# Storing the distance bias once for every query and reading it back in query order

## What was changed

GpSimd stores each head's row 128 times, once for every query, and reads it back from element 127 on with a pitch of 398 elements between partitions, into `bias` itself. The second transfer is issued after the zeroing of the key buffers. The reversed identity, its 12 products and the 12 copies from PSUM are gone; VectorE waits for the transfer ahead of the attention loop.

```diff
-    ("ident", P), ..., ("mean32", P), ("flip", P), ("before", P), ("ones", P),
+    ("ident", P), ..., ("mean32", P), ("before", P), ("ones", P),
...
-                if l == 0:
-                    pe.wait_ge(bias_loaded, 16)
-                    for h in range(N_BIAS):
-                        key = ("bias", h)
-                        o = open_job(key)
-                        close(pe.matmul(o[:, 0:T], const("flip"), bias_rev[:, h, :], start=True, stop=True), key)
...
-                if l == 0:
-                    for h in range(0, N_BIAS, 2):
-                        o = full(act, ("bias", h))
-                        drain(nc.scalar.copy(bias[:, h, :], o[:, 0:T]), ("bias", h))
...
-                    for h in range(1, N_BIAS, 2):
-                        o = full(dve, ("bias", h))
-                        drain(V.tensor_copy(bias[:, h, :], o[:, 0:T]), ("bias", h))
-                    for h in range(N_BIAS):
-                        drained(dve, ("bias", h))
+                    dve.wait_ge(bias_loaded, 16)
...
             drained(pool, ("dist",))
-            pool.dma_start(dist_dram, dist[0:N_BIAS, :]).then_inc(dist_stored, 16)
-            pool.wait_ge(dist_stored, 16)
-            pool.dma_start(bias_rev, bass.AP(tensor=dist_dram.tensor, offset=0,
-                                             ap=[[1, P], [N_DIST, N_BIAS], [1, T]])).then_inc(bias_loaded, 16)
-            pool.wait_ge(bias_loaded, 16)
+            full(pool, ("z", 0, "qa1"))
+            pool.dma_start(dist_dram, dist[0:N_BIAS, :].unsqueeze(1).to_broadcast([N_BIAS, P, N_DIST])).then_inc(
+                dist_stored, 16)
...
                 G.memset(probs_t[:, :, META * P:META * P + P], 0.0).then_inc(zeros_set, 1)
+                if l == 0:
+                    pool.wait_ge(dist_stored, 16)
+                    pool.dma_start(bias[:, :, :], bass.AP(tensor=dist_dram.tensor, offset=P - 1,
+                                                          ap=[[N_DIST - 1, P], [P * N_DIST, N_BIAS],
+                                                              [1, T]])).then_inc(bias_loaded, 16)
...
-    dist_dram = nc.dram_tensor("dist_scratch", (N_BIAS, N_DIST), F32, kind="Internal").ap()
+    dist_dram = nc.dram_tensor("dist_scratch", (N_BIAS, P, N_DIST), F32, kind="Internal").ap()
```

More of the change, by code:

```diff
@@ L101 @@
 N_CONST = _columns(CONST_COLS, [
-    ("ident", P), ("mean_d", P), ("eps", 1), ("mean64", P), ("mean32", P), ("flip", P), ("before", P), ("ones", P),
+    ("ident", P), ("mean_d", P), ("eps", 1), ("mean64", P), ("mean32", P), ("before", P), ("ones", P),
     ("dup", 2 * P), ("iota", CAP), ("iota8", N_EXPERTS), ("inv_count", 2 * T)])
@@ L247, in plan_banks @@
         add(("kd", l, 1))
-        if l == 0:
-            for h in range(N_BIAS):
-                add(("bias", h))
         for n, s, c, o, v, fin, tr in unit_steps(l):
@@ L423, in build @@
         probs_t = work[:, (SCORE_SLOTS + PROB_SLOTS) * T:].rearrange("p (s t) -> p s t", s=2)
-        bias_rev = work[:, 0:N_BIAS * T].rearrange("p (h t) -> p h t", h=N_BIAS)
         rstd = sb("rstd", [P, 2, T])
@@ L1989, in shape_constants @@
     put("mean32", (i[:, None] // B_QK == i[None] // B_QK) / B_QK)
-    put("flip", np.eye(P)[::-1])
     put("before", i[:, None] < i[None])
```

## What the kernel has to compute

```python
n = qpos[:, None] - kpos[None, :]
bias = table_b[t5_bucket(jnp.maximum(n, 0))]          # 32 buckets, 12 heads
s = s + jnp.transpose(bias, (2, 0, 1))[None, :, None]
s = jnp.where((n >= 0) & ..., s, NEG)
p = jax.nn.softmax(s, axis=-1)
```

## Where the time went without the edit

| | |
|---|---|
| time, median of 3 | 1565.35 us (1564.52 to 1566.3) |
| profiled execution, own time | 1564.12 us |
| its span | 1562.4 us |
| TensorE busy | 1483.8 us, 95% of the span |
| VectorE, ScalarE, GpSimd busy | 1194.7, 1009.9, 63.8 us |
| chain of waits, share by engine | PE 87%, DVE 6%, issue 3%, ACT 2%, DMA 1% |
| bias products (L939) in the chain, between 30 and 125 us | 5.8% |

### One profiled run, no edit

One profiled execution on the slowest core, in us unless ns is written; L12 is line 12 of the kernel. 1 busy time (PEld: TensorE's weight loads), 2 busy tenths in 40 slices (PEclk: granted clock), 3 DMA queues, 4 the chain that ended last, 5 costly groups with the idle time before them and its releaser, 6 DMA issues.

```text
span 1562.4 us, 23535 instructions
## 1 busy us (share of the span) xinstructions
PE 1483.8 (95%) x8124; PEld 1277.8 (82%) x8124; DVE 1194.7 (76%) x1517; ACT 1009.9 (65%) x1339; POOL 63.8 (4%) x81
## 2 busy tenths in 40 slices
PE   6998899999898899999999999999999999999994
PEld 5987799999887778888888888888888888887883
DVE  5756455444767488989988989889988988898984
ACT  4345344433445367877777777878778778877782
POOL 0150000000122000000000000000000000000001
PEclk9998999999998999999999999999999999999997
DMA  9520255545321499999999999999999999999942
GB/s 310 170 63 1 81 167 185 174 160 179 109 82 55 154 352 373 365 344 372 370 339 377 371 332 381 370 330 381 375 333 383 358 367 354 364 377 336 367 163 95
DMA packets 209321, 422.56 MB, mean 270 GB/s; under 512 B 6688, under 2 KB 63192, under 8 KB 209256
## 3 DMA queue, kind: packets, MB, share of 16 engines
q1 hardware_dynamic: 206544, 412.18, 74.6%
q0 software_dynamic: 2160, 7.98, 1.4%
q10 hardware_dynamic: 552, 1.53, 0.3%
HBM read 416.41 MB, written 5.26 MB: 270 GB/s over the span
## 4 chain that ended last, share of the span: by engine, by line
PE 87%; DVE 6%; issue 3%; ACT 2%; DMA 1%; POOLq 0%; DVEq 0%; POOL 0%; SPq 0%; ACTq 0%
PE bank L1144 13%; PE bank L1142 13%; PE bank L1143 13%; PE bank L1169 6%; PE bank L1171 6%; PE bank L1170 6%; PE bank L755 5%; PE bank L754 5%; PE bank L753 5%; PE bank L1102 2%; PE bank L1154 1%; PE bank L900 1%; PE bank L976 1%; PE bank L979 1%; PE bank L978 1%
## 5 line engine op out<-in xcount | busy, mean ns | idle before, releaser
L1729 DVE TENSOR_TENSOR w_lo<-ring,w_hi 128x1024 fp32r<-128x1024 f32 x672 | 797.5, 1222 | 115.1 <-ACT w_hi L1407 102.5
L1407 ACT CAST w_hi<-ring 128x1024 fp32r<-128x1024 f32 x672 | 699.5, 1053 | 194.1 <-PE bank L1171 99.5
L1142 PE MATMUL bank<-w_hi,te_hi 128*128 128x512 f32 x896 | 353.4, 394 | 1.7 <-DVE arena L1776 1.7
L1144 PE MATMUL bank<-w_hi,te_lo 128*128 128x512 f32 x896 | 349.9, 391 | 0.0
L1143 PE MATMUL bank<-w_lo,te_hi 128*128 128x512 f32 x896 | 349.0, 390 | 0.0
L1500 DVE TENSOR_TENSOR t_lo<-ring,t_hi 128x1024 fp32r<-128x1024 f32 (+1 forms) x103 | 121.8, 1202 | 106.5 <-ACT t_hi L1235 106.4
L1144 PEld LDWEIGHTS bank<-w_hi,te_lo 128*128 128x128 f32 x896 | 168.2, 188 | 35.8
L1142 PEld LDWEIGHTS bank<-w_hi,te_hi 128*128 128x128 f32 x896 | 168.3, 188 | 35.6 <-issue 1.8
L1143 PEld LDWEIGHTS bank<-w_lo,te_hi 128*128 128x128 f32 x896 | 168.4, 188 | 34.2
L1169 PE MATMUL bank<-w_hi,hid_hi 128*128 128x512 f32 x448 | 179.2, 400 | 2.3 <-DVE hid_lo L1841 2.3
L1171 PE MATMUL bank<-w_hi,hid_lo 128*128 128x512 f32 x448 | 176.8, 395 | 0.0
(11 more groups left out here) (222 smaller groups left out, 1830.0 us busy)
## 6 DMA issues: line engine op xcount, KB each, us to landing
ring<-in_w_exp_gate SPq DMA_DIRECT2D x112, 1024.0 KB, 6.7
ring<-in_w_exp_up SPq DMA_DIRECT2D x112, 1024.0 KB, 7.0
ring<-in_w_exp_down SPq DMA_DIRECT2D x112, 1024.0 KB, 6.8
ring<-in_w_in SPq DMA_DIRECT2D x14, 1024.0 KB, 8.8
ring<-in_w_ffn_gate SPq DMA_DIRECT2D x11, 1024.0 KB, 5.3
ring<-in_w_ffn_up SPq DMA_DIRECT2D x11, 1024.0 KB, 5.3
ring<-in_w_out SPq DMA_DIRECT2D x8, 1024.0 KB, 5.9
ring<-in_w_ffn_down SPq DMA_DIRECT2D x8, 1024.0 KB, 5.2
```

Source lines behind the costliest of these rows:

```text
L1142: pe.matmul(o[:, :], te_hi[:, k, :], hi[:, cols], start=k == 0, stop=False)
L1144: ins = pe.matmul(o[:, :], te_lo[:, k, :], hi[:, cols], start=False, stop=k == KT - 1)
L1407: nc.scalar.copy(w_hi[:, n % SLOTS, :], unit_weights(n)).then_inc(unit_rounded, 1)
L1729: V.tensor_tensor(w_lo[:, n % SLOTS, :], unit_weights(n), w_hi[:, n % SLOTS, :].bitcast(F32), ALU.subtract).then_inc(unit_split, 1)
```

## Measured

The edit hardly moved the run time (-0.2%).

| | before | after |
|---|---|---|
| time, median | 1565.05 us (14 runs) | 1562.06 us (14 runs, 1560.5 to 1563.95) |
| ratio | | 0.998, 95% interval 0.9972 to 0.9988 |
| profiled execution, own time (span) | 1564.12 us (1562.4 us) | 1562.56 us (1560.9 us) |

What follows compares the result with a forecast made beforehand. TensorE was taken to bound the kernel where the change acts; removing 5.66 us of bias products gives 3.9 us, as ScalarE's key copies take the rest: 1565.35 - 3.9 = 1561.4 us, range 1558.8 to 1565.0 us.

Steps and rivals of the forecast that it cites:

- The bias products were on the path: Layer 0, before the first score product: TensorE spends 5.66 us on 12 bias products, on the path that sets the end.
- The score products would wait for ScalarE's key copies: Layer 0: first score product starts at about 85.2 instead of 89.14 us, after the last key copy, giving 3.9 us.
- Everything behind would move up by as much: After the first score product: all later work, the ring's refills too, comes earlier by the same 3.9 us.
- The large store would take 14 us and the bias land at 62 us: DMA off the path: 2.45 MB store issued at 34.3 us, bias landing over 20 us ahead of use at about 85 us.
- The way to the other side, a store several times slower than estimated: Bias landing at 92 us instead of 62 would give about 1568 us; slower by over 0.2% had chance 0.05.
- The clock would spread the result by its dips in the attention: Layer 0 attention: stretches at granted clock 0.66 and 0.50 may lengthen or move with 5.66 us of dense products gone.

## Afterwards

### Why the prediction held in its direction and missed two of its steps

**The bias products were on the path: right, and the main cause.** The kernel is 3.0 us faster (1.9 to 4.4) because TensorE no longer forms 12 products by the reversed identity, 5.66 us of them, between the key products and the first score. A kernel with the new transfers but with such products and their copies kept took 1565.58 us, as much as the one before within its uncertainty; taking them away gives 3.5 us by the medians and 2.7 us by the ratios to the kernel before. The transfers by themselves gave nothing.

**The score products would wait for ScalarE's key copies, so that 3.9 us and not 5.66 come in at this place: right.** From the first key product to the first score it was 6.41 us before and 2.43 us after, 3.98 us less, with 1.35 us of idle TensorE released by the last key copy. With eight copies added on ScalarE the first score came 2.26 us later and the kernel took 1564.63 us, 2.6 us more.

**Everything behind would move up by as much: this step failed, by 0.6 us in the profiles.** The stage from the first score to the first residual add took 74.55 us before and 75.15 us after, so that 3.98 us had become 3.38 us there, and the whole kernel shows 3.0 us; the difference between these two is within the interval. The loss stands already where VectorE scales the first group's attention output: 13.90 us behind the first score before and 13.91 us with the products kept, but 14.49 us after, and 14.48 and 14.47 us in two more kernels without products. Of these 0.59 us, 0.52 is one VectorE operation on 128x8 elements. It takes 0.17 us alone, lasted 0.49 us before and 1.01 us after, each time until the end of the GpSimd cast beside it, because the scores moved up and GpSimd's casts did not. With the casts started only behind this operation, it and the next of its kind were 2.13 us shorter and the first group's output came 2.15 us sooner, the second group's 1.6 us.

Still, nothing of that reached the end: the stage took 75.25 us and the kernel 1562.34 us. A third such operation had grown from 0.70 to 2.14 us, and a stretch of 10.84 us at full clock became one of 12.42 us at a granted clock of 0.79. So the collision explains the loss in the first group; what it is worth in the kernel's time, and whether the fall of the clock follows from the earlier finish, is not shown.

For such a collision the Trainium skill, "SBUF — State Buffer", section "SBUF: two separate sides", has a pair of ports that VectorE and GpSimd take in turns for a whole instruction, among others when a VectorE operation with two inputs in on-chip memory meets a GpSimd operation that reads there. The trace agrees: the 0.17 us operation ended with the cast, at 95.5 us.

**The large store would take 14 us and the bias land at 62 us: this step failed.** The store took 37.9 us and the bias landed at 85.3 us, 2.4 us and not over 20 us ahead of its use. I had carried the rate of a read into 128 partitions (1632 KB in 9.6 us) over to a store that reads only 12 partitions, each 128 times. With the same store reading 12 partitions four apart, of another tile, it took 20.7 us, so that the source makes up 17.2 of the 23.9 us by which the estimate was short. That it cost nothing all the same was luck, by that margin of 2.4 us: with the small transfers of before and no products the kernel took 1561.72 us, 0.3 us less, which the runs don't resolve.

The Trainium skill, "SBUF — State Buffer", section "Door 1: The DMA port swizzle", says that groups of four partitions share a DMA port of about 27.2 GB/s, with partitions 32 apart on the same one. By it partitions 0 to 11 use three ports, with four partitions each, and 0, 4, ... 44 use eight, the fullest with two. An estimate from that page is 4 x 128 x 1596 bytes at 27.2 GB/s = 30 us for the first and 15 us for the second. The runs agree with the ratio (20.7 against 37.9 us is 0.55) and are longer than the estimate, with the weights streaming beside them.

**The way to the other side, a store several times slower than estimated: real, but priced too high.** I said about 1568 us for a bias that lands at 92 us. With the store issued 10.9 us later the bias landed only at 96.0 us, and the kernel took 1567.8 us. TensorE ran ahead for four heads, until 91.41 us, so that lateness is paid from about there and not from the time of the first use, 87.7 us in the changed kernel.

**The clock would spread the result by its dips in the attention: right in kind.** Stretches at half clock moved (124 us before, 144 us after). A spread that I had not named comes earlier: in eight profiles, one of each kernel, TensorE reached the key products anywhere from 82.95 to 85.32 us.

### What to carry to other kernels

Before an item is taken off the critical engine, find what the next instruction needs besides it: here ScalarE's key copies, hidden under the products, kept 1.35 us of TensorE idle, and a second look at the same stage shows how much is left to win. For a transfer that is off the path, work out its landing from a transfer with the same source and not only the same size: one that reads a few neighbouring partitions many times over ran at 65 GB/s, and a margin of 2.4 us turned into a loss of 5.7 us when the issue came 10.9 us later. Gains below a microsecond in a stage whose clock rises and falls should be read between landmarks and confirmed at its end, since 1.6 us won early were gone some 12 us later.

### What the runs showed of the hardware

- A store of 2394 KB from partitions 0 to 11 took 37.9 us (37.9, 37.9, 38.0 and 38.3 us in four other kernels, one of which issued it 10.9 us later), and 20.7 us from partitions 0, 4, ... 44 of another tile. While the slow one ran, 1 MB chunks of output weights took 19.5 us to land instead of 7.3 us, at no cost that these runs resolve.
- A VectorE operation of 0.17 us lasted up to 2.14 us beside GpSimd's cast and subtraction of weights, until the GpSimd instruction ended.
- After an idle stretch of 5.47 us TensorE ran at half its clock (1.2 GHz) for some 10 us, until between 106 and 107 us; after one of 3.6 us the granted clock was 0.66 over a window of 4 us, and four products took up to 2.16 us instead of 1.16; after one of 1.35 us they took 1.16 us.
